# Experts with at most 128 rows: row parts stationary and split weights moving in fp32r, weights loaded in 1 MB parts, and the first two dense jobs in halves

### Which function is being tuned?

```python
def swiglu(h, w1, w3, w2):
    return (jax.nn.silu(h @ w1) * (h @ w3)) @ w2

# layer 0
x = x + swiglu(rms_norm(x, g_ffn[0]), w1[0], w3[0], w2[0])
# layer 1
h = rms_norm(x, g_ffn[1])                      # 512 rows
top_logit, top_e = lax.top_k(h @ w_router[0], 2)
gates = jax.nn.softmax(top_logit, axis=-1)
# for each expert e: the rows that chose it, 1024 (row, expert) pairs in all
y_e = swiglu(h[rows_of_e], e_w1[0, e], e_w3[0, e], e_w2[0, e])
x[rows_of_e] += gate * y_e
out = rms_norm(x, g_final)
```

### What was edited?

A thirteenth class, for units of at most 128 rows, is added to the twelve. In it `gate_up_by_rows` takes the turned rows as the stationary operand, in a high and a low fp32r part, and moves 256 weight columns at a time (128 of gate, 128 of up), three products for each of 8 blocks of `D`. The result has rows on partitions, so the product `eh` is turned by one transpose on TensorE (`hidden_turned`) and copied out by ScalarE (`hidden_out`) before `down_step`. ScalarE and VectorE make the high and low parts of the gate and up weights in every unit, of whatever size, two steps ahead. The weights come in 1 MB parts of two steps, with seven slots for gate and up and two for down; `e_w1` and `e_w3` are laid out on the host so that a partition reads 8 KB in one piece. A gate or up slot is given back after the product of its second step. In the dense layer the first gate and the first up job each run in two halves of 256 columns, the first halves around the last turn of the second norm.

```diff
-FC = 4
-CHUNKS = FE // FC
-SLOTS = 7
-SLOT = ND * FC * P
-PARTS = 3 * CHUNKS
+QN = FE // 2
+SLOT = ND * UNIT
+GU_SLOTS, DN_SLOTS = 7, 2
+AHEAD_PARTS = [("g", 0), ("u", 0), ("g", 1), ("u", 1), ("d", 0), ("g", 2), ("u", 2), ("d", 1), ("g", 3)]
 EHS = 4
+GIVEN_HT = 2
 GIVEN_GU, GIVEN_FREE, GIVEN_Y, GIVEN_TURN = FE, 4, 4, 2
 Y_TURNS = {2: (0, 1), 4: (2, 3)}
-CLASSES = [132, 138, 144, 148, 154, 160, 168, 176, 192, 208, 224, 256]
+SMALL = 128
+CLASSES = [SMALL, 132, 138, 144, 148, 154, 160, 168, 176, 192, 208, 224, 256]
...
+        gu_slots = [home(i) for i in (6, 7, 13, 10, 12, 0, 1)]
+        dn_slots = [home(i) for i in (11, 2)]
+        gate_up = [v.rearrange("p (k c) -> p k c", k=ND) for v in gu_slots]
+        down = [v.rearrange("p (f c) -> p f c", f=2) for v in dn_slots]
...
+        eh_parts = [e_high[:, b * SLOT:(b + 1) * SLOT].rearrange("p (m k c) -> p m k c", m=2, k=ND) for b in range(2)]
+        el_parts = [v[:, :].rearrange("p (m k c) -> p m k c", m=2, k=ND) for v in (e_low_0, e_low_1)]
...
+            def load_part(e, kind, q):
+
+                if kind == "d":
+                    src = a["e_w2"][0][e][2 * q * P:(2 * q + 2) * P, :].rearrange("(f p) c -> p f c", p=P)
+                    sp.dma_start(down[q % DN_SLOTS], src).then_inc(dn_in[q % DN_SLOTS], 16)
+                    return
+                i = (2 * q + (kind == "u")) % GU_SLOTS
+                src = a["e_w1" if kind == "g" else "e_w3"][0][e][q]
+                sp.dma_start(gate_up[i], src).then_inc(gu_in[i], 16)
...
+                    sp.wait_ge(gu_free, u * FE + (2 * q + 2 + GIVEN_FREE))
...
+                    order = [("u", 3), ("d", 2)]
+                    for q in range(4, QN):
+                        order += [("g", q), ("u", q), ("d", q - 1)]
+                    for part in order:
+                        slot_used(u, *before(*part))
+                        load_part(e, *part)
...
+            def gate_up_columns(j, b, half):
+
+                at = slice(half * UNIT, (half + 1) * UNIT)
+                parts_made(split_of("w", j))
+                for k in range(ND):
+                    for w, xx in ((1, xh3), (0, xl3), (0, xh3)):
+                        last = nc.tensor.matmul(b[:, at], w5[:, j, w, k, :], xx[:, k, at],
+                                                start=(k == 0 and w == 1 and half == 0),
+                                                stop=(k == ND - 1 and xx is xh3 and w == 0 and half == 1),
+                                                skip_group_check=True)
+                return last
...
+                    if t == NT and l == 0:
+                        emptied_upto(l, "h2", 1, 1)
+                        gate_up_columns(0, take(l, "g", 0), 0)
                     if 1 <= t <= NT:
                         norm_turn(l, "h2", t - 1)
+                    if t == NT and l == 0:
+                        gate_up_columns(1, take(l, "u", 0), 0)
...
+                        if j < 2:
+                            emptied_upto(l, "h2", NT - 1, 1)
+                            gate_up_columns(j, ps[:, J.bank(l, "gu"[j], 0), :], 1).then_inc(filled, 1)
+                            continue
...
+            def banks_given(u, f):
+                pe.wait_ge(gu_free, u * FE + (f - 1 + GIVEN_FREE))
+                pe.wait_ge(h_out, u * FE + (f - 1 + GIVEN_HT))
...
+            def gate_up_by_rows(u, f, k0, k1):
+
+                b = ps[:, f % 2, :].rearrange("p (m s) -> p m s", m=2)[:, :, 0:P]
+                if k0 == 0:
+                    banks_given(u, f)
+                    pe.wait_ge(e_high_made, u * (2 * FE) + 2 * (f + 1))
+                    pe.wait_ge(e_low_made, u * FE + (f + 1))
+                for k in range(k0, k1):
+                    if f == 0 and k % 2 == 0:
+                        pe.wait_ge(xt_low_made, u * 4 + (k // 2 + 1))
+                    for r, w in ((xth3, el_parts), (xtl3, eh_parts), (xth3, eh_parts)):
+                        last = nc.tensor.matmul(b, r[:, k, :], w[f % 2][:, :, k, :],
+                                                start=(k == 0 and w is el_parts),
+                                                stop=(k == ND - 1 and r is xth3 and w is eh_parts))
+                if k1 == ND:
+                    last.then_inc(gu_filled, 1)
+
+            def hidden_turned(u, f):
+
+                pe.wait_ge(gu_free, u * FE + (f + 1 + GIVEN_FREE))
+                nc.tensor.transpose(ps[:, f % 2, 0:P], eh[:, f % EHS, 0:P], ident).then_inc(h_turned, 1)
...
+                if n == SMALL:
+                    pe.wait_ge(h_out, u * FE + (f + 1 + GIVEN_HT))
+                    hid = h_turn[:, f % 2, :]
+                else:
+                    pe.wait_ge(gu_free, u * FE + (f + 1 + GIVEN_FREE))
+                    hid = eh[:, f % EHS, 0:n]
+                w = down[q % DN_SLOTS]
                 for d in range(ND):
                     at = (d % 2) * UNIT
-                    last = nc.tensor.matmul(ps[:, 2 + d // 2, at:at + n], w[:, i, d * P:(d + 1) * P], eh[:, f % EHS, 0:n],
+                    last = nc.tensor.matmul(ps[:, 2 + d // 2, at:at + n], w[:, i, d * P:(d + 1) * P], hid,
...
-                gate_up_step(u, f, n)
+                if n == SMALL:
+                    gate_up_by_rows(u, f, 0, ND // 2)
+                    if f == 1:
+                        hidden_turned(u, 0)
+                    gate_up_by_rows(u, f, ND // 2, ND)
+                else:
+                    gate_up_step(u, f, n)
...
+                    if n == SMALL:
+                        hidden_turned(u, f)
...
+                nc.scalar.copy(xth3[:, 2 * i:2 * i + 2, :], src[:, :, 0:P])
+                nc.scalar.copy(XT[:, 2 * i:2 * i + 2, :], src).then_inc(turn_out, 1)
+
+            def e_high_part(u, f, m):
+
+                i = (2 * (f // 2) + m) % (2 * QN)
+                if f >= 2:
+                    act.wait_ge(e_low_made, u * FE + (f - 1))
+                act.wait_ge(gu_in[i % GU_SLOTS], (u * 4 + (4 if f >= FE else 0) + (i // GU_SLOTS + 1)) * 16)
+                nc.scalar.copy(eh_parts[f % 2][:, m], gate_up[i % GU_SLOTS][:, :, (f % 2) * P:(f % 2 + 1) * P])\
+                    .then_inc(e_high_made, 1)
+
+            def hidden_out(u, f):
+
+                act.wait_ge(gu_free, u * FE + (f + 1 + GIVEN_FREE))
+                act.wait_ge(h_turned, u * FE + (f + 1))
+                nc.scalar.copy(h_turn[:, f % 2, :], ps[:, f % 2, 0:P]).then_inc(h_out, 1)
...
+                        if f < FE - 1:
+                            e_high_part(u, f + 2, 0)
+                            hidden_out(u, f)
+                            e_high_part(u, f + 2, 1)
+                    rows_out(u, 0, 8)
+                    rows_out(u, 1, 8)
+                    hidden_out(u, FE - 1)
+                    rows_out(u, 2, 8)
+                    rows_out(u, 3, 8)
+                    e_high_part(u, FE + 1, 0)
+                    e_high_part(u, FE + 1, 1)
+                    results_emptied(u)
...
+            def xt_low_part(u, i):
+
+                dve.wait_ge(turn_out, u * 8 + (i + 1 + GIVEN_TURN))
+                ks = slice(2 * (i % 4), 2 * (i % 4) + 2)
+                tt(xtl3[:, ks, :], XT[:, ks, 0:P], xth3[:, ks, :], ALU.subtract).then_inc(xt_low_made, 1)
+
+            def e_low_part(u, f, m):
+
+                dve.wait_ge(e_high_made, u * (2 * FE) + (2 * f + m + 1))
+                src = gate_up[((2 * (f // 2) + m) % (2 * QN)) % GU_SLOTS][:, :, (f % 2) * P:(f % 2 + 1) * P]
+                last = tt(el_parts[f % 2][:, m], src, eh_parts[f % 2][:, m], ALU.subtract)
+                if m:
+                    last.then_inc(e_low_made, 1)
...
+                        if f < FE - 1:
+                            e_low_part(u, f + 2, 0)
+                            e_low_part(u, f + 2, 1)
...
+        if name in ("e_w1", "e_w3"):
+            v = v.reshape(1, NE, ND, P, QN, UNIT).transpose(0, 1, 4, 3, 2, 5)
...
```

More of the change, by code:

```diff
@@ L264, in trunk @@
         ring = sb("weight_ring", 2 * RING)
+        gains_at = nc.sbuf_base
         gains = sb("gains", 3 * D + RQ + RKV)
@@ L367, in trunk, with home @@
         rl = small[:, 52:60].rearrange("p (b t) -> p b t", b=2)
[L370 to L374, removed]
+        def home(i):
+            return A0[:, 4 * D + SLOT * i:4 * D + SLOT * (i + 1)] if i < 8 else ring[:, SLOT * (i - 8):SLOT * (i - 7)]
+        gu_slots = [home(i) for i in (6, 7, 13, 10, 12, 0, 1)]
+        dn_slots = [home(i) for i in (11, 2)]
+        gate_up = [v.rearrange("p (k c) -> p k c", k=ND) for v in gu_slots]
+        down = [v.rearrange("p (f c) -> p f c", f=2) for v in dn_slots]
+        e_high = nc.alloc_sbuf_tensor_at("e_high", [P, 2 * SLOT], F32R, offset=A0_at + 4 * (4 * D + 3 * SLOT))
+        e_low_0 = nc.alloc_sbuf_tensor_at("e_low_0", [P, SLOT], F32R, offset=A0_at + 4 * (4 * D + 5 * SLOT))
+        e_low_1 = nc.alloc_sbuf_tensor_at("e_low_1", [P, SLOT], F32R, offset=ring_at)
```

(127 more changed lines are left out.)

25 lines of the change are left out of this document (11 added, 14 removed).

### What did one profiled run look like?

One profiled execution on the slowest core, in us unless ns is written; L12 is line 12 of the kernel. 1 busy time (PEld: TensorE's weight loads), 2 busy tenths in 40 slices (PEclk: granted clock), 3 DMA queues, 4 the chain that ended last, 5 costly groups with the idle time before them and its releaser, 6 DMA issues.

```text
span 2431.8 us, 40194 instructions
## 1 busy us (share of the span) xinstructions
PE 2378.2 (98%) x16824; PEld 2224.7 (91%) x16825; DVE 739.0 (30%) x1499; ACT 571.4 (23%) x1116; POOL 121.1 (5%) x108
## 2 busy tenths in 40 slices
PE   7999999999999999989999999999999999999997
PEld 7888878888879888779999999999999999999996
DVE  5566744344745566640010010010010100101004
ACT  4355522222432465421010010010010110101102
POOL 1130100000001120010000000000000000000001
PEclk9999999999999999999999999999999999999999
DMA  8210234443320210467776567778786777887883
GB/s 259 102 51 1 85 113 161 156 156 130 113 107 28 87 51 9 156 260 288 284 280 243 220 226 270 267 287 300 286 305 243 282 294 290 316 300 286 312 315 119
DMA packets 204700, 488.50 MB, mean 201 GB/s; under 512 B 5105, under 2 KB 31872, under 8 KB 204144
## 3 DMA queue, kind: packets, MB, share of 16 engines
q1 hardware_dynamic: 193408, 434.60, 48.5%
q0 software_dynamic: 8944, 42.91, 5.6%
q10 hardware_dynamic: 2176, 8.39, 0.8%
HBM read 465.17 MB, written 37.49 MB: 207 GB/s over the span
## 4 chain that ended last, share of the span: by engine, by line
PE 93%; DVE 3%; ACT 1%; DMA 1%; issue 1%; SPq 0%; DVEq 0%; ACTq 0%
PE ps L1084 35%; PE ps L1099 18%; PE ps L983 10%; PE ps L788 5%; PE ps L994 5%; PE ps L934 4%; PE ps L766 3%; PE ps L809 1%; PE ps L811 1%; PE ps L808 1%; PE ps L799 1%; PE ps L800 1%; PE ps L801 1%; PE ps L1040 1%; DMA weight_ring<-in_w_ukv_dram 1%
## 5 line engine op out<-in xcount | busy, mean ns | idle before, releaser
L1084 PE MATMUL ps<-hT,attention_arena 128*128 128x132 f32 (+3 forms) x4096 | 523.1, 284 | 1.2 <-ACT hT L1447 0.9
L1084 PEld LDWEIGHTS ps<-hT,attention_arena 128*128 128x128 f32 x4096 | 505.0, 190 | 1.8 <-issue 1.8
L1933 DVE TENSOR_TENSOR attention_arena<-ps,attention_arena 128x256 f32<-128x256 f32 x224 | 95.0, 424 | 1173.4 <-ACT attention_arena L1468 1173.4
L1084 PE MATMUL ps<-hT,weight_ring 128*128 128x132 f32 (+3 forms) x3072 | 394.8, 284 | 0.0
L1084 PEld LDWEIGHTS ps<-hT,weight_ring 128*128 128x128 f32 x3072 | 379.9, 190 | 0.0
L1468 ACT ACTIVATE attention_arena<-ps 128x256 f32<-128x256 f32 x224 | 85.8, 383 | 1132.5 <-PE ps L1084 1132.4
L1099 PE MATMUL ps<-attention_arena 128*128 128x132 f32 (+3 forms) x2048 | 266.7, 284 | 0.0
L1099 PEld LDWEIGHTS ps<-attention_arena 128*128 128x128 f32 x2048 | 254.6, 190 | 0.0
L983 PE MATMUL ps<-x_high,w_parts 128*128 128x512 f32 x704 | 224.1, 399 | 1.6 <-DVE x_low L1692 1.6
L1099 PE MATMUL ps<-attention_arena,weight_ring 128*128 128x132 f32 (+3 forms) x1536 | 200.1, 284 | 0.0
L1099 PEld LDWEIGHTS ps<-attention_arena,weight_ring 128*128 128x128 f32 x1536 | 190.9, 190 | 0.0
(11 more groups left out here) (268 smaller groups left out, 2608.4 us busy)
## 6 DMA issues: line engine op xcount, KB each, us to landing
attention_arena<-in_e_w_dram SPq DMA_DIRECT2D x96, 2048.0 KB, 12.2
weight_ring<-in_e_w_dram SPq DMA_DIRECT2D x72, 2048.0 KB, 12.3
weight_ring<-in_w_dram SPq DMA_DIRECT2D x22, 1024.0 KB, 7.9
weight_ring<-in_w_dram SPq DMA_DIRECT2D x4, 2816.0 KB, 10.2
weight_ring<-in_w_o_dram SPq DMA_DIRECT2D x4, 2048.0 KB, 7.7
attention_arena<-rows_by_slot POOLq DMA_DIRECT2D x8, 1024.0 KB, 11.1
results_by_slot<-attention_arena ACTq DMA_DIRECT2D x8, 1024.0 KB, 9.3
weight_ring<-in_w_in_dram SPq DMA_DIRECT2D x2, 3072.0 KB, 11.4
```

The lines of the kernel that those rows point to most:

```text
L1084: last = nc.tensor.matmul(ps[:, f % 2, m * UNIT:m * UNIT + n], w[:, k, i * P:(i + 1) * P], XT[:, k, 0:n], start=(k == 0), stop=(k == ND - 1))
L1933: tt(eh[:, f % EHS, :], ps[:, f % 2, UNIT:2 * UNIT], esil[:, f % 2, :], ALU.mult).then_inc(gu_free, 1)
```

### What were the times without the change?

| | before |
|---|---|
| median of 3 runs | 2431.91 us (2431.5 to 2433.26) |
| profiled execution | 2433.51 us, span 2431.8 us |
| granted TensorE clock, mean | 0.992 |
| busy in the span: PE, DVE, ACT | 98%, 30%, 23% |
| PE's share of the chain that ended last | 93% |
| experts run | 1083 to 2402 us of the span |
| gate and up of the experts, L1084 | 523.1 + 394.8 us busy |
| down of the experts, L1099 | 266.7 + 200.1 us busy |
| SiLU, L1468 (ACT), mean | 383 ns |
| product, L1933 (DVE), mean | 424 ns |
| high part of 128x1024 weights, L1340 (ACT), mean | 838 ns |
| low part of 128x1024 weights, L1681 (DVE), mean | 959 ns |
| four 128x128 float32 transposes, L1052 (PE, x8 records) | 1.04 us |
| PE idle at the first dense job, L983, until `x_low` | 3.5 us |
| moved by DMA over the span | 488.50 MB, mean 201 GB/s |

### What happened to the run time?

Run time went down by 1.2%.

The changed kernel takes 2403.74 us (median of 4 runs, 2401.69 to 2406.46) against 2431.7 us for the kernel before in the same session: ratio 0.9883, 95% interval [0.9871, 0.9895]. That is 28 us or 1.2% faster, clear of the noise. It is 38 us above the 2366 us that was forecast and outside the range of 2345 to 2392 us. The profiled execution has a span of 2403.6 us against 2431.8, granted clock 0.992 as before.

A forecast was written before the change was run, and what follows sets the result against it. TensorE was taken to bound the experts; 74 us from five units and up to 3.5 us from halves, less about 3 us at the start, 1 us per unit end and 5 us stalls, gave 66 us off: 2366 us, range 2345 to 2392.

The forecast's parts named there:

- How many units are small: Experts: all five units of the 132 class most likely have at most 128 rows, perhaps only four; 114 rows each left.
- the 74 us of the sum: Small units: a step falls from 5.40 to about 4.87 us, saving 15 us over 28 steps, 74 us over five units.
- Gate and up with 256 moving columns: Small unit's step: 24 fp32r products at about 0.12 us take 2.9 us, where gate and up took 3.60 us.
- The transpose: Hidden block in each small step: adds about 0.22 us, a quarter of four that take 0.9 us.
- The borders of a small unit: Losses of about 3 us before the first unit, waiting for first weight parts, and about 1 us at each unit end.
- ScalarE and VectorE fit into a step: New work, ScalarE 0.38 + 2 x 0.84 + about 0.3 us, VectorE 0.42 + 2 x 0.96 us, fits, also in large units.
- The loads: Faster units need 44.0 MB in about 136 us, 324 GB/s; slots hold 9 MB instead of 14; 5 us allowed for stalls.
- The fear that the weight slots or the split parts would hold up every step: Slots or the silu/split chain delay TensorE 0.2 us in all 224 steps; near 2477 us; slower given 0.06.
- The halves of the dense jobs: Dense layer's first gate and up jobs, each run in two halves: save up to 3.5 us.

### Why was the prediction wrong?

**The main cause of the measured time.** The kernel is 28 us faster because three expert units, those with at most 128 rows, each became 12 to 13 us shorter (154.7 to 142.3, 141.7 and 142.4 us, 37.7 us in all), of which 9.5 us were given back: 4.7 us in the other five units and 4.8 us in the tail. TensorE also began the last work before the experts about 9 us earlier, but lost all of it in a stall before the first unit. With the small path taken out and all else of the change kept, the kernel took 2445.3 us, so the path, with the stall that its code brings, is worth 41.6 us; without it the change is 12.6 us slower than the kernel before.

**How many units are small: the step that failed.** A unit is the rows of one expert. The prediction counted five units, all those of the 132 class, because the rows left for them average 114 at most. Three have at most 128 rows and two have 129 to 132. An average says nothing on how the rows are spread, and this one number carried 30 of the 74 us of the sum. With units of up to 132 rows also sent down the small path, which computes 128 rows of them and leaves the others out, five units take it and the kernel took 2372.3 us, inside the forecast range. That is 31.4 us less than the changed kernel, and the two further units became 16.0 and 14.1 us shorter. The run also starts the first unit 7.6 us earlier and loses about 5 us elsewhere, so terms that cancel have a part in its nearness to 2366 us.

**Gate and up with 256 moving columns: right, a little too dear.** The pitch was carried on from 512 and 384 columns to 0.12 us at 256. Of the trace after, two rows of one step:

```profile
1614.12 0.28 PE L1180 MATMUL ps<-e_high,xt_high 128*128 128x256 f32 x1
...
1616.58 0.28 PE L1180 MATMUL ps<-e_high,xt_high 128*128 128x256 f32 x1
```

There are 21 pitches between them, 0.117 us each, half of the 0.232 us at 512 columns. A step takes 4.745 us, where 4.87 was forecast and 5.40 measured before. That is 18.3 us saved over 28 steps rather than 15. The transpose was put at 0.22 us, a quarter of 0.9 us for four, where the table before has 1.04 us busy for four; what is left of a step beside gate and up (2.81 us) and down (1.78 us) is about 0.15 us.

**The borders of a small unit: mis-sized.** About 1 us was allowed at a unit's end, and about 3 us before the first unit for its first weight parts. (With 1 us for each of five units the forecast's terms add up to 64 to 65 us, not 66.) The first unit, which has 129 to 132 rows, does not read split parts and waited 1.26 us with the code in a better place; when it took the small path it waited 4.48 us. Of the 18.3 us that the steady steps save, 5 to 6 us are lost in each small unit. The first two steps, 9.0 us before, take 11.4 to 13.2 us, where steps at the new rate would need about 7.5 us. The longest, 13.2 us in the last unit, also ran at a lower granted clock, 0.57 from 2235 to 2239 us, after the wait. TensorE waits 2.4 to 2.7 us there for the first product, since ScalarE starts the SiLU 4 us late: 3.46 us at the start of its loop with nothing to release it, and 1.28 us of table load. It also waits 0.7 to 1.0 us for split parts in the second step, and 1.0 and 1.5 us for ScalarE at step 26 of two of the three.

**ScalarE and VectorE fit into a step: right, for durations that were read wrongly.** The prediction took 0.84 and 0.96 us for a high and a low part of 128x1024. Those are means over two shapes, as "(+1 forms)" in their rows of the profile page says: 44 of the 88 are 128x512. The parts of 128x1024 take 1.05 and 1.22 us in the experts. Even so the small units' steady steps show no wait.

**The loads: right, and less of a risk than feared.** With 1 MB parts and 9 MB of slots the new path ran at 335 GB/s with TensorE busy throughout, and at 316 to 325 GB/s in the run with five small units. The fear that the weight slots or the split parts would hold up every step, ending near 2477 us, did not come true in any unit.

**The halves of the dense jobs: right in kind.** Up to 3.5 us were forecast. With both jobs whole again the kernel took 2408.6 us, so they are worth about 4.8 us in the whole; when the last work before the experts begins they are worth 5.5 us. Besides idle time they remove a stretch at a lower clock: before, TensorE had stood for 4.5 of the 6.5 us up to 351 us and the granted clock was 0.50 from 348 to 356 us; now it is 1.00.

**Where code lies: not in the prediction at all.** TensorE stood idle for 10.0 us before the first unit and then ran its first matmuls with the clock at 0.50, which made the first unit 2.7 us longer. Before the change, the code of the 132 class followed the chain of branches that picks a class; the code of the small class now lies between them, and the first unit has 129 to 132 rows. With the small class's code moved to the end and nothing else changed, the idle time was 1.3 us and the clock 1.00. The trace shows code coming in during the stall: the queue q8 moved 16 KB packets at 1073.2, 1078.5 and 1078.9 us, between 1073.1 and 1083.2 us. The page "Runtime: NRT & Kernel Launch" of the Trainium skill, section "Instruction fetch mechanics", has a rule for this: a taken branch to a target outside the pages at hand waits until its page has been fetched. By that rule the trace agrees: a stall in which code packets arrive, gone when only the order of code changes. Yet that kernel took 2403.9 us, no less than the changed one, since new stalls came up at the last step of four units (1.29 us in a 132 unit, and 1.01, 0.75 and 2.84 us in the small ones). In each of the four a code packet starts 2.5 to 3.1 us before TensorE goes on, and the changed kernel has no stall there. That these are fetches of code too rests on that coincidence; no run isolated it. What made the long stall 10 us long, when its last packet was done at 1080.9 us, is open as well.

**What stays open.** TensorE was 9 us ahead before the experts; the halves explain 5.5 us of it, and what gave the rest was not tried. The tail is 4.8 us longer, and 5.8 us with the small path taken out, so it does not come from that path. ScalarE stands 3.9 us without a releaser on leaving its loop, TensorE waits 5.4 us for it there, and the granted clock is 0.69 from 2378 to 2384 us, where it was 1.00 in the tail before; no run took this away.

### What carries over to other kernels?

When a change acts only below a threshold, find out how many cases lie below it, not their average; a class that reads "up to 132" says nothing about 128. Where code is picked at run time, a new variant also changes where all the others lie. Look for idle time with no releaser at each jump, set the packets of the queues that load code beside it, and check the whole kernel after reordering: here the idle time moved and did not vanish. A path with one more hand-over in each step (here silu, product, transpose, copy) pays at every start and end of a unit, so count borders as well as steps.

### What was not expected of the hardware?

- At a jump of TensorE to code that did not follow, it stood for 10.0 us once, more than a whole step of a unit, and the clock was 0.50 for the next matmuls: 64 of them took 9.87 us instead of 7.46.
- Waits of 2.7 and 3.0 us in the first steps of two small units were followed by a granted clock of 0.57 and 0.51 over the next 4 us; after one of 2.5 us in another it stayed at 1.00.
- ScalarE's loop, whose code got longer, shows idle time without a releaser at its start: 21.0 us in 6 places, up to 4.0 us each, where the kernel before had none in the experts. In each of them the queue q14 moved a code packet.
- The same 132-column unit with the same instructions took 155.4 us in one kernel and 157.0 us in another that differs only in the order of code.
